# Joining two attention maps by products on TensorE, with a 16-bit table look-up and a sixth place for fetched rows

## The edit

1. The join of maps 8 to 15. DVE no longer computes the joined tile. It writes `SHARE`, the unit matrix (128x128) times the scalar; PE forms the transpose of each block as a sum of two products, map 0 with the unit matrix and map 1 with `SHARE`. There is one `SHARE`, so from map 9 on DVE first waits until the map before is turned (`att_full`).
2. The look-up. ACT copies both positions to 16 bit (`PLACE`), at its own "y" in the list; DVE waits for it at "yc" (`place_copied`), where both comparisons now stand, with 16-bit operands (`LOOK` holds the constants). The two halves of the tables are added (16-bit) before the sum.
3. The sixth place: `Y[:, 0, :]` takes rows once the last "ru" row of block 0 has read it.
4. The planner's costs of "y" and "yc" are lower, and rows are placed between them, so the list differs from 390 us on.

```diff
+        return first() + second() + sums() + keys() + rows(n > 0) + columns()
...
         if kind == "yc":
-            return 4.5 if n >= NUNIT else 2.5
+            return 4.2 if n >= NUNIT else 2.4
         if kind == "y":
-            return 2.5 if n >= NUNIT else 1.9
+            return 1.4 if n >= NUNIT else 1.2
...
-        work += on("y", n) + rows(2) + on("yc", n) + rows(1)
+        work += on("y", n) + rows(2) + on("yc", n) + rows(2)
...
+        SHARE = DTS[:, 0:4, :].rearrange("p m n -> p (m n)")
...
+            read = ROWSEQ[("ru", NSLOT - 1)]
...
+                if s == read + RING + 1:
+                    last_in[LAST] = read
+                    free.insert(sum(last_in.get(k, -1) < read for k in free), LAST)
...
+                    if i < 2 * DH:
+                        last = nc.tensor.transpose(PS[3][:, at], PP[:, i % 2, 0, at], IDENT)
+                    else:
+                        nc.tensor.matmul(PS[3][:, at], PP[:, i % 2, 0, at], IDENT, start=True, stop=False)
+                        last = nc.tensor.matmul(PS[3][:, at], PP[:, i % 2, 1, at], SHARE, start=False, stop=True)
...
+                elif step == "y":
+                    _, _, _, _, _, POS, _, PAB, _, PLACE = pick_space(kind_of(i))
+                    act.wait_ge(place_found, YTH[(step, i)] + 1)
+                    for m, src in enumerate((POS[:, :, :].rearrange("p h k -> p (h k)"), PAB[:, 4, :])):
+                        nc.scalar.activation(PLACE[:, m, :], src, ACT.Copy).then_inc(place_copied, 1)
...
-                link(tt(table[:, :, TOPK:], bc(pos, 2, TOPK), bc(COLS[:, V_FIRST:V_FIRST + TOPK], 1, nh * TOPK), ALU.is_ge))
-                link(tt(PAB[:, 4, :], pos, PAB[:, 3, :], ALU.bitwise_and))
+                tt(PAB[:, 4, :], pos, PAB[:, 3, :], ALU.bitwise_and).then_inc(place_found, 1)
...
-                link(tt(table[:, :, 0:TOPK], bc(IOTA[:, 0:TOPK], 1, nh * TOPK), bc(PAB[:, 4, :], 2, TOPK), ALU.is_equal))
+                dve.wait_ge(place_copied, 2 * YTH[("y", n)] + 2)
+                tt(table[:, :, TOPK:], bc(PLACE[:, 0, :], 2, TOPK), bc(LOOK[:, 0, :], 1, nh * TOPK), ALU.is_ge)
+                link(tt(table[:, :, 0:TOPK], bc(LOOK[:, 1, :], 1, nh * TOPK), bc(PLACE[:, 1, :], 2, TOPK), ALU.is_equal))
...
-                last = nc.vector.reduce_sum(isel.rearrange("p j k -> p k j"),
-                                            table.rearrange("p k (j c) -> p k j c", c=TOPK), AXX)
+                folded = table.rearrange("p k (j c) -> p k j c", c=TOPK)
+                link(tt(folded[:, :, :, 0:TOPK // 2], folded[:, :, :, 0:TOPK // 2], folded[:, :, :, TOPK // 2:], ALU.add))
+                last = nc.vector.reduce_sum(isel.rearrange("p j k -> p k j"), folded[:, :, :, 0:TOPK // 2], AXX)
...
-                    stt(PP[:, i % 2, 0, 0:n], PP[:, i % 2, 1, 0:n], RS[:, 2, 0:1], PP[:, i % 2, 0, 0:n],
-                        ALU.mult, ALU.add).then_inc(at_ready, 1)
+                        if i > 2 * DH:
+                            dve.wait_ge(att_full, i)
+                        ts(SHARE, IDENT, RS[:, 2, 0:1], None, ALU.mult).then_inc(at_ready, 1)
```

More of the change, by code:

```diff
@@ L35 @@
 MORE = 8
+LAST = RING + MORE
 HB = NB // 2
@@ L204, in whole @@
     def whole(n):
-        return [item for step in pick(n) for item in step()]
+        first, second, sums, keys, columns = pick(n)
+        return first() + second() + sums() + keys() + rows(n > 0) + columns()
     o += many("cv", 14, 16) + many("W", 0, 4) + many("K", 0, 2) + on("ks k1", 1) + many("W", 4, 8) + many("K", 2, 4)
@@ L411, in pick_space @@
                     part(5 * nh * TOPK).bitcast(U32).rearrange("p (j k) -> p j k", j=5),
-                    part(nh * TOPK).bitcast(BF16).rearrange("p (h m) -> p h m", m=2 * TOPK))
+                    part(nh * TOPK).bitcast(BF16).rearrange("p (h m) -> p h m", m=2 * TOPK),
+                    part(nh * TOPK).bitcast(BF16).rearrange("p (j k) -> p j k", j=2))
         KEYS_A = Q2F[:, 0:PH * NKEY].rearrange("p (a n) -> p a n", n=NKEY)
@@ L453, in block_program @@
         used, h_ready, gelu_done = sem("used"), sem("h_ready"), sem("gelu_done")
-        row_in = [sem(f"row_in{i}") for i in range(RING + MORE)]
+        row_in = [sem(f"row_in{i}") for i in range(LAST + 1)]
         sel_ready, selt_full, selt_done = sem("sel_ready"), sem("selt_full"), sem("selt_done")
@@ L522, in ring_places @@
         def ring_places():
-            free, found, count, last_in = list(range(RING)), [], [0] * (RING + MORE), {}
+            free, found, count, last_in = list(range(RING)), [], [0] * (LAST + 1), {}
+            read = ROWSEQ[("ru", NSLOT - 1)]
             left, now, opened = [list(sp) for sp in SPACES], [None] * MORE, {}
             for s, step in enumerate(ROWSEQ):
+                if s == read + RING + 1:
+                    last_in[LAST] = read
+                    free.insert(sum(last_in.get(k, -1) < read for k in free), LAST)
                 for m in range(MORE):
@@ L539, in ring_places @@
                 count[k] += 1
-                at = now[k - RING][0] if k >= RING else None
+                at = now[k - RING][0] if RING <= k < LAST else None
                 found.append((k, count[k], last_in.get(k), at, opened.pop(k, None)))
@@ L556, in row_place @@
             k, _, _, at, _ = PLACES[s]
+            if k == LAST:
+                return Y[:, 0, :]
             return UV[:, k, :] if k < RING else BIG[:, at:at + DM]
@@ L870, in transpose_map @@
                 for kb in range(i // DH + 1):
-                    last = nc.tensor.transpose(PS[3][:, kb * P:(kb + 1) * P],
-                                               PP[:, i % 2, 0, kb * P:(kb + 1) * P], IDENT)
+                    at = slice(kb * P, (kb + 1) * P)
+                    if i < 2 * DH:
[3 more added lines that the diff above has]
+                        last = nc.tensor.matmul(PS[3][:, at], PP[:, i % 2, 1, at], SHARE, start=False, stop=True)
                 last.then_inc(att_full, 1)
@@ L1392, in _ @@
             dve.wait_ge(ld_par, 48)
+            nc.vector.tensor_copy(LOOK[:, 0, :], COLS[:, V_FIRST:V_FIRST + TOPK])
+            nc.vector.tensor_copy(LOOK[:, 1, :], IOTA[:, 0:TOPK])
             nc.vector.tensor_copy(WC[:, 0:4], COLS[:, V_SSD:V_SSD + 4])
@@ L1580, in choice_space @@
                 table = TABLE.rearrange("p (k m) -> p k m", m=2 * TOPK)
-                return b, q, nh, to, isel, table, TOPS, POS, TOPI, PAB, VAL
+                return b, q, nh, to, isel, table, TOPS, POS, TOPI, PAB, VAL, PLACE
             def rows_of_choice(n):
-                b, q, nh, to, isel, table, TOPS, POS, TOPI, PAB, VAL = choice_space(n)
+                b, q, nh, to, isel, table, TOPS, POS, TOPI, PAB, VAL, PLACE = choice_space(n)
                 g = G[:, b, to].rearrange("p (h k) -> p h k", k=TOPK)
```

17 lines of the change are left out of this document (12 added, 5 removed).

## What the kernel has to compute

```python
# differential attention: two softmax maps per head, the second subtracted with a scalar lam
sc = jnp.einsum('bqhjd,bkhjd->bhjqk', qi, kf) * scale
p = jax.nn.softmax(jnp.where(mask, sc, -jnp.inf), axis=-1)
attn = p[:, :, 0] - lam * p[:, :, 1]
o = jnp.einsum('bhqk,bkhd->bqhd', attn, vf)

# experts: top 16 of 128 per half, top 16 of the sums, then their two indices looked up
s_half, i_half = lax.top_k(sc, 16)
top_s, top_pos = lax.top_k(cand, 16)
idx = jnp.take_along_axis(cand_idx, top_pos, axis=-1)
u_sel, v_sel = u[idx], v[idx]            # 128 experts a token, of 16384
h = gelu(einsum('td,thkd->thk', xb, u_sel))
out = einsum('thk,thkd->td', g * h, v_sel)
```

## Where the time went without the edit

| | |
|---|---|
| median of 3 runs | 1382.82 us |
| profiled execution, its own time | 1382.48 us |
| its span, first to last instruction | 1380.7 us |
| instructions | 16366 |
| PE busy | 1344.0 us |
| VectorE (DVE) busy | 1070.0 us |
| ScalarE (ACT) busy | 434.3 us |
| GpSimd (POOL) busy | 608.5 us |
| DMA | 476.20 MB, 345 GB/s on average |

### Its profile

How to read it: one execution, slowest core, us unless ns; L and a number is a source line. 1 busy time by engine, 2 the same in 40 slices (tenths; PEclk the granted TensorE clock), 3 DMA queues, 4 the chain that set the end, 5 groups by cost and what they waited for, 6 DMA issues and landing times.

```text
span 1380.7 us, 16366 instructions
## 1 busy us (share of the span) xinstructions
PE 1344.0 (97%) x5450; PEld 941.1 (68%) x5450; DVE 1070.0 (77%) x2415; ACT 434.3 (31%) x1220; POOL 608.5 (44%) x532
## 2 busy tenths in 40 slices
PE   8999999999999999999999999999999999999993
PEld 6656648567588999999999999974444444444441
DVE  4635445799899999999998999988677667765667
ACT  2633532444412121113787887750000000000000
POOL 0000001632856653382555555645657544544541
PEclk9999999999999999999999999999999999999997
DMA  8432234985999999999899999999999999999997
GB/s 318 158 112 93 117 143 180 365 302 199 403 396 411 409 407 391 349 398 389 334 405 391 398 385 397 385 379 367 411 409 410 409 409 409 410 409 409 409 409 311
DMA packets 123923, 476.20 MB, mean 345 GB/s; under 512 B 13888, under 2 KB 14400, under 8 KB 117312
## 3 DMA queue, kind: packets, MB, share of 16 engines
q0 software_dynamic: 76032, 276.86, 51.1%
q1 hardware_dynamic: 47520, 197.78, 36.7%
q10 hardware_dynamic: 288, 0.52, 0.1%
HBM read 471.17 MB, written 3.93 MB: 344 GB/s over the span
## 4 chain that ended last, share of the span: by engine, by line
PE 47%; DVE 23%; DMA 20%; issue 5%; POOL 2%; ACT 2%; DVEq 0%; SPq 0%; ACTq 0%; POOLq 0%
PE BANKS L999 14%; PE BANKS L797 11%; DMA BIG<-u,IDX 11%; DMA BIG<-v,IDX 9%; PE BANKS L1039 8%; DVE X L1775 7%; PE BANKS L789 6%; PE BANKS L1034 4%; DVE BIG L1770 2%; DVE BIG L1536 1%; DVE BIG L1532 1%; DVE BIG L1539 1%; POOL BIG L1825 1%; DVE UV L1770 1%; DVE BIG L1606 1%
## 5 line engine op out<-in xcount | busy, mean ns | idle before, releaser
L1825 POOL DMA_INDIRECT UV<-u,IDX x150 | 172.4, 1150 | 406.6 <-DVE IDX L1613 258.3
L1825 POOL DMA_INDIRECT UV<-v,IDX x157 | 180.9, 1152 | 143.6 <-DVE UV L1770 69.2
L1775 DVE SCALAR_TENSOR_TENSOR X<-UV,HG,X 128x1024 f32<-128x1024 f32 x157 | 201.1, 1281 | 38.0 <-DMA UV<-v,IDX 36.2
L1039 PE MATMUL BANKS<-T,BIG 128*128 128x512 f32 x512 | 225.2, 592 | 0.0
L1039 PE MATMUL BANKS<-Y,BIG 128*128 128x512 f32 x512 | 225.1, 592 | 0.0
L999 PE MATMUL BANKS<-T 128*128 128x240 f32 x1024 | 215.6, 366 | 0.3 <-DMA T<-u_t 0.3
L1770 DVE SCALAR_TENSOR_TENSOR UV<-UV,Y 128x1024 f32<-128x1024 f32 x150 | 182.8, 1222 | 40.4 <-DMA UV<-u,IDX 39.8
L999 PE MATMUL BANKS<-T,Y 128*128 128x240 f32 x992 | 209.0, 366 | 0.0
L999 PEld LDWEIGHTS BANKS<-T 128*128 128x128 f32 x1024 | 192.0, 190 | 12.6 <-DMA T<-u_t 0.6
L999 PEld LDWEIGHTS BANKS<-T,Y 128*128 128x128 f32 x992 | 185.8, 190 | 11.5
L1039 PEld LDWEIGHTS BANKS<-Y,BIG 128*128 128x128 f32 x512 | 97.3, 190 | 122.5 <-issue 122.2
(11 more groups left out here) (284 smaller groups left out, 1277.8 us busy)
## 6 DMA issues: line engine op xcount, KB each, us to landing
T<-u_t SPq DMA_DIRECT2D x64, 512.0 KB, 6.8
T<-v SPq DMA_DIRECT2D x64, 512.0 KB, 6.8
Y<-v SPq DMA_DIRECT2D x64, 512.0 KB, 6.8
Y<-u_t SPq DMA_DIRECT2D x62, 512.0 KB, 6.8
BIG<-w_in SPq DMA_DIRECT2D x23, 1024.0 KB, 6.9
BIG<-w_q SPq DMA_DIRECT2D x16, 1024.0 KB, 7.7
BIG<-w_out SPq DMA_DIRECT2D x8, 1024.0 KB, 6.8
UV<-v,IDX POOLq DMA_INDIRECT x157, 8.7
```

The costliest lines, as they stand in the source:

```text
L1039: return nc.tensor.matmul(PS[6 - 2 * t + n][:, :], HBUF[:, j, t * P:(t + 1) * P], STREAM[j % NS][:, n * HALF:(n + 1) * HALF], start=(j == ...
L1775: stt(xb, row, HG[:, n % 2, i % UNIT:i % UNIT + 1], xb, ALU.mult, ALU.add).then_inc(used, 1)
L1825: pool.indirect_dma_start(row_place(s), None, v if kind == "rv" else u, bass.IndirectOffsetOnAxis(at, 0)).then_inc(row_in[k], 16)
```

## Forecast, written ahead of the run

PE bounds up to 373 us, DVE to 667, PE through the v products, then leftover rows. v products start 6.9 + 9.7 = 16.6 us later, less 8.3 of rows: span +8.3, forecast 1391.0 us, range 1380.5 to 1396.0.

## Measured

The kernel needs nearly the same time, 0.43% more.

The changed kernel takes **1388.48 us** (median of 6 runs, 1386.9 to 1391.4) against 1382.95 for the kernel before (6 runs, 1382.34 to 1383.38): ratio 1.0043, 95% interval 1.0031 to 1.0055. It is slower by 4.3 to 7.6 us. The forecast was 1391.0, with 0.70 on slower. Its profiled execution took 1387.59 us, with a span of 1385.8, 5.1 more than before's 1380.7.

What follows compares the result with a forecast made beforehand.

Steps and rivals of the forecast that it cites:

- Part 1: Second attention, last eight maps: joining on PE adds 9.4 us of products, 2.5 covered, so PE leaves 6.9 us later.
- part 3: Look-up copies by ACT: DVE stands still 4.6 us at unit 2 and 0.4 us at unit 4.
- no PE wait from 296 us to the residual products: Attention: PE would no longer wait there, and DVE would be idle instead.
- Part 2: 16-bit look-up in DVE's closed chain: comparisons gain nothing, fold and shorter sum take 2.4 us off.
- rival 1: Look-up comparisons run two at a time, 8.4 us saved; 1385.2 us, within 0.2%; chance 0.17.
- the wait vanishes there: Unit 0 (231 us): a like 4 us wait for copies vanishes because DVE was idle 3.8 us until 245.00.
- rival 3: ACT, waiting at "y" for lagging DVE, is late with gelu and PE runs out of banks: 1395.0 us; chance 0.1.
- Part 4: Six rows move into DVE's closed chain, costing 7.2 us; 8.3 us back at the end; sixth place costed at nothing.
- DMA is full: From row 226 to 920 us: DMA share 1.02, so one more transfer in flight gains nothing.
- Rival 4: Rows beside the v products cost 1.95 us each, so six give back 11.7 us: 1387.6 us; no separate chance.
- The sum: DVE lags 9.8 us, 9.7 passed to PE; v products 16.6 us later; span grows 8.3 us.
- Rival 2: Attention: DVE sets the stage and covers PE's extra work; 1381.0 us, or 1375.1 with half-price comparisons; chance 0.13.

Runs made afterwards that it cites:

- look-up alone: Kernel before plus the changed look-up (ACT copies, both comparisons behind them, halves folded), with old order, planner costs, join and no sixth place: 1389.62 us, ratio 1.0043.
- join alone: Kernel before with only the join of the two maps moved to TensorE: 1392.36 us, ratio 1.0063.
- copies on DVE: Changed kernel with the two 16-bit copies made by VectorE itself, directly ahead of the comparisons: 1386.65 us, ratio 1.0032 against the kernel before.

## Afterwards

### Why the prediction was right, and where it was not

The direction and its reasons held; the total, +8.3 on the span, measured +5.1. By its own steps:

**Part 1, the join: right.** Records are 0.11 us apart and PE gained 9.0 us of busy time in the attention (9.4 forecast). The stage added 7.0 us in each of four kernels with the join, 6.9 forecast. The 7.9 of the changed kernel is this and 0.9 us that DVE brought along, which belongs to part 3. The sign "no PE wait from 296 us to the residual products" failed in a small way: PE waited 0.8 at the turning and 0.6 and 0.5 at the residual products. In company the join is worth less than alone (2.6 against 8.7 us); the prediction did not look at that overlap.

**Part 2, the look-up: right.** Comparisons stayed at 0.69 and 1.22 us, and rival 1 (half of that) fell. The Trainium skill's page Vector Engine (DVE) Microarchitecture Reference, section 5.1, had told this case (a repeated element runs at 1x); all 12 executions of L1627 agree with it (0.683 to 0.693 us for 512 elements, 1.217 to 1.220 for 1024). The rule on the Trainium skill's page VectorE: DVE Perf Modes, section on the perf-mode tier table, 16-bit tensor_tensor at 2x, holds here for L1630 and L1632 (1024 in 0.69) and not for the comparisons. That the repeated element and not the comparison itself is the reason is not shown: no run had a 16-bit comparison without one. The second half of the big look-up took 5.6 us (491.44 to 497.07).

**Part 3, the round trip through ACT: right in place, too dear at unit 2, missed at unit 0.** The 4.6 us forecast measured 2.74, the 0.4 at unit 4 measured 0.42. The step took both engines from before's trace and asked when ACT would have the copies; but DVE arrived 8.0 us late there, and ACT, which follows PE, had its copies ready at 403.4, only 6.2 later than the 397.2 of the working; PE's clock fits the difference (below). In the trace that the forecast was made from, the granted clock was down behind the residual products, which made PE and the ACT behind it some 1.7 us late at this place; in the three kernels with the copies on ACT and the full clock there the wait was 2.7. In "look-up alone", where the clock was down again, it was 5.6, or 4.4 with the 1.2 us of the row that is missing there. That the forecast of 4.6 was too dear fits the chance of one execution. At unit 0 the wait of 4 us did occur (4.0), and **"the wait vanishes there" is a step that failed**: it looked at DVE's own idle time and not at what unit 0's index sets off. The first fetches start 3.8 us later, DVE waits for rows instead, and 0.9 us was left at the attention (1.9 to 3.3 in the other three kernels with the copies on ACT), which PE paid in full. The worry that ACT would be late for PE (rival 3) did not come true: ACT waited 4.3 us for DVE at unit 3 and 25.2 us at five later copies, up to 9.1 at once, and no wait of PE beside them is put down to it.

**Part 4, the rows: the cost in DVE right, the number given back too small.** The six rows by the order are there (314 done instead of 308 with the order alone), at 7.1 us in DVE's chain, 7.2 forecast. Given back at the end were 16.2 - 5.1 = 11.1 us, where 6 x 1.39 = 8.3 was forecast: the largest error of the sum. The price of a row held, for the last three still end 1.39 us apart; the number did not. At 440 us behind the start of the v products the changed kernel is eight rows ahead of before (525 and 517), and 8 x 1.39 = 11.1. The sixth place, costed at nothing, is worth 3.6 us on the kernel before, but it does not account for the two extra rows here: the order alone is seven ahead, and the changed kernel without the place eight. The extra rows of these two are gained in the first 50 us of the v products (21 and 22 rows done there, 19 in before), where DMA was not full (374 GB/s in before, 409 later). "DMA is full" was read from the mean over 667 to 1346 us; it holds from 970 us on, where the place indeed widened nothing. Why these kernels take more rows at first was not found, so the cause of this error stays open in part. Rival 4 named 11.7 us, near this and for another reason: six rows at 1.95 each.

**The sum.** DVE's lag at look-up 4 was 15.7: 8.0 brought along, and 7.7 for the rows, the stall and the gain of the look-ups (forecast without unit 4's 0.4: 9.4). PE's lag at the v products was 16.2 against 16.6 forecast, but made up otherwise: 8.0 (not 6.9), less 0.5 until the scatter, plus 6.9 at the third scatter product and 2.3 up to the fifth, in which the clock was down, less 0.5. "PE idle 8 to 10 us before the scatter products" was 6.6 us of idle; the rest of the forecast's 9.7 was paid at the lower clock, which the prediction had no term for. From forecast to result: 8.3 + 1.1 (8.0 out of the attention instead of 6.9, 0.9 of it brought in from unit 0) - 1.5 (passed on behind it: 8.2, not 9.7) - 2.8 (rows) = 5.1. The errors have both signs, and part of the closeness is luck. One sign did not follow from the sum even as it stood: rows from about 1376 to 1382.6 are five at 1.39 us, not eight or nine, and in before 11 ended behind PE, not fourteen; in after it was three.

**Rivals 1 to 3 fell.** Rival 2 asked for 0.2 us for the two products of a block and found 0.45. What it saw rightly, that DVE can be what sets the attention, is true of the kernel with the look-up: there 5 of the 8 us were lost already, 1.9 of them ahead of the stage.

### What to carry to other kernels

Fold before you sum, when the values are 16-bit already; convert for a comparison only where a row shows that the comparison gets faster, and then on the engine that needs it, since an engine that works far ahead or behind turns two small copies into a wait of 3 to 6 us. Costs of two edits in the same stretch do not add: the look-up's 2 to 3 us within the attention vanished beside the join's 7.0, so undoing one of two gains little, and parts must be tried alone and left out in turn. When a wait is said to vanish in another engine's idle time, ask what the delayed result sets off; here it was the first fetches. And the mean of a long stretch can hide a part in which a resource is not full. One more place for rows in flight, costed at nothing, was worth more on the kernel before than any other edit that was tried alone.

### What the runs showed of the hardware

A wait of PE costs more than its length, and not always. Behind the residual products every kernel has the same wait of 2.1 us (PE for ACT, L789 before and L802 after). In the 5 us behind it the granted clock was 0.66 in four executions (before, join alone, look-up alone, copies on DVE) and 1.00 in the other six, after among them; that is 0.34 x 5 = 1.7 us. The two windows, of before and then of after:

```profile
378.60:383.60 5.00, 5.00 (x16) 4.10 (x17) 4.93 (x16) 1.85 (x6) 3.78 (x5) 0.66 1.01 406
```

```profile
386.60:391.60 5.00, 5.00 (x23) 4.42 (x24) 4.93 (x16) 2.22 (x7) 3.78 (x5) 1.00 1.01 404
```

What decides between the two was not found. Behind the scatter's waits of 4.5 to 6.9 us it fell in all six kernels that have them, to 0.50 to 0.68 over 5 us, 1.6 to 2.5 us more. In the look-up alone it fell to 0.66 behind a wait of 2.6 us there, and with the sixth place alone it stayed at 1.00 behind one of 1.7.

One more destination for fetched rows widened nothing where DMA was full: 50 us behind the start of the v products all ten kernels, five with it and five without, move 409 or 410 GB/s.
